# State space tables of the second layer, emitted step by step over both stages of the first MLP

## The chip, the cores and the metric

One Trainium2 chip, 8 NeuronCores; each core computes one element of the batch (a sequence of 2048 tokens of width 1024), with no exchange between cores. A core has TensorE (PE, matmuls into PSUM, 8 banks of 128 x 512 f32), VectorE (DVE), ScalarE (ACT), GpSimd (POOL) and SyncE (SP); here the last two mostly issue DMAs. The metric is the device time of the slowest core, in microseconds.

## What is computed

Two layers, each a token mixer of four branches (one is a state space model, SSM) and an MLP, then a norm:

```python
for l in range(DEPTH):                                  # DEPTH = 2
    h = rmsnorm(x, norm1_g[l]) * (1.0 + sc1) + sh1
    z = h @ w_in[l]
    yb = ssm_mixer(zs, ssm_lam_re[l], ...)              # complex diagonal, both directions
    ...
    x = x + g1 * (merged @ w_out[l])
    h2 = rmsnorm(x, norm2_g[l]) * (1.0 + sc2) + sh2
    f = jnp.square(jax.nn.relu(h2 @ w_ff1[l])) @ w_ff2[l]
    x = x + g2 * f
return rmsnorm(x, final_g)
```

The SSM is computed in blocks of 8 tokens with tables that depend on its parameters alone: input maps (BT), output maps (C), the kernel within a block (K), and sines and cosines of angles. For layer 0 they are made at the start; for layer 1 during the MLP of layer 0, and stored to DRAM.

## The kernel before

Each engine has a program of its own, in which the order of the work is written out by hand. Between engines stand semaphores: `Flag.mark` counts an event, `P.wait_ge(flag, event)` waits for it. Stages end with `join`, where each engine waits for all others.

**The MLP** runs over four parts p = 0 to 3. p // 2 is the half of the tokens (1024), p % 2 the half of the hidden width (2048). A part has two stages. In the first (f1), for g = 0 to 31 of the part, PE computes 8 matmuls into bank `2 + g % 3` (L917), ACT squares it into `fsq[g % 2]` (L1328), DVE multiplies by "greater than 0" into `f1` (L1838). PE waits for DVE's g - 3, ACT for DVE's g - 2. In the second (w2, loop over o, 16 per part) PE computes 16 matmuls into bank `5 + o % 2` (L928) and DVE adds the result to x (L1849); PE waits for DVE's o - 2. RMS norms of the next tokens stand at o = 18 and 23, inside the w2 stage of p = 1 (`pe_rms`, L541; `act_rms_*`, L958 to L973; `dve_rms`, L1371). Weights come through POOL's queue: f1's four loads of a part into two buffers (L1987), w2's eight into three (L1992), each issued when its buffer's last reader is done. So the first two f1 loads of the next part follow directly on the load for di = 7, which waits for the w2 group o = 9. Behind p = 2's last w2 load stands one of 1 MB for the next layer (`win`, L1995).

**The tables** of the second layer are made in quarters q = p. A quarter has 13 steps s, and step s is called on PE, ACT and DVE behind the o-th group of the w2 stage, o % 16 = s:

- `dve_prep` s = 0: 11 small operations (scaled copies of B and C, `bb`), s = 1, 2: three operations each on 128 x 1024 elements that make `bx` (L1515, L1484, L1522); s = 3 to 6: three each for the C tables (L1534, L1484, L1536); s = 7: two small ones that make K (L1543, L1544) from `banks[1]`; s = 8 to 12: for four units u, four operations on 256 elements (L1555), then one on 1024 (L1548), between them ACT's rounding.
- `pe_prep` s = 3 to 6: four matmuls each that turn `bx` into banks 1 and 7 (L575); s = 6 also 24 small ones for K (L581 to L583).
- `act_prep` s = 3 to 6: two evictions each into `BTo` (L1098); s = 8 to 12: rounding of unit u (L1112), then its sine (L1106). The buffers `angs` lie over `BTo`, so the first sine waits until BT is stored (`bt_out`), and that of unit u waits for the store of unit u - 2 (`ang_out`).
- `sp_prep` on SP's queue, in this order: C table (s = 4, L2038), C table, inputs of the next quarter, BT (s = 6, L2045), 15 small stores of K (s = 7, L2049), a store of 256 KB per unit (s = 9 to 12, L2053).

Parameters of the SSM for the whole layer (`act_params`, `dve_params`, two parts each) stand ahead of ACT's g = 4 and 10 and of DVE's g = 7 and 14, in p = 0.

Of the kernel before, what the change touches and what calls it, by code (L numbers as in the profile page):

```python
# [10 lines left out]
AF = mybir.ActivationFunctionType  # L11
# [337 lines left out]
def emit_program(table):  # L349
# [14 lines left out]
    with ExitStack() as st:  # L364
# [195 lines left out]
        def pe_prep(P, l, q, s):  # L560
# [326 lines left out]
        def pe_program(pe):  # L887
# [9 lines left out]
            for l in range(DEPTH):  # L897
# [8 lines left out]
                for p in range(4):  # L906
                    hf = p // 2
                    for fc in range(16):
                        fi = p * 4 + fc // 4
                        P.wait_ge(w1_in[fi % 2], l, fi)  # L910
                        for t2 in range(2):
# [6 lines left out]
                            mm.then_inc(f_mm.sem, f_mm.mark(l, "f1", g))  # L918
                    for do in range(8):
                        di = p * 8 + do  # L920
                        P.wait_ge(w2_in[di % 3], l, di)
                        for t2 in range(2):
# [11 lines left out]
                            if l + 1 < DEPTH and o % 16 < 13:  # L934
                                pe_prep(P, l + 1, p, o % 16)
# [151 lines left out]
        def act_prep(P, l, q, s):  # L1087
# [11 lines left out]
            if s >= 9:  # L1099
                u = 4 * q + s - 9  # L1100
                P.wait_ge(a_fr, l, u)
                if u % 4 < 2:
                    P.wait_ge(bt_out, l, q)
                else:
                    P.wait_ge(ang_out[u % 2], l, u - 2)
                act.activation(out=B.angs[u % 2], in_=B.tv[1], func=AF.Sin, scale=B.turnsc[:, u % 2:u % 2 + 1]).then_inc(a_sin.sem, a_sin.mark(l, u))  # L1106
            if 8 <= s < 12:
                u = 4 * q + s - 8
                P.wait_ge(a_tx, l, u)
                if u % 4 > 0:  # L1110
                    P.wait_ge(a_sin, l, u - 1)
                act.activation(out=B.tv[1], in_=B.tv[0], func=AF.Identity, bias=B.magicc[:, 0:1]).then_inc(a_ta.sem, a_ta.mark(l, u))  # L1112
# [183 lines left out]
        def act_program(act):  # L1296
# [11 lines left out]
            for l in range(DEPTH):  # L1308
# [12 lines left out]
                for p in range(4):  # L1321
                    for g in range(p * 32, p * 32 + 32):
# [3 lines left out]
                        if l + 1 < DEPTH and g in (4, 10):  # L1326
                            act_params(P, l + 1, g // 10)
                        act.activation(out=B.fsq[g % 2], in_=banks[2 + g % 3], func=AF.Square).then_inc(f_act.sem, f_act.mark(l, g))  # L1328
                    if p == 1:
                        P.wait_ge(f_mm, l, "f1", 63)  # L1330
                        act_rms_sq(P, l, 1, 2, B.f_rms)
                    for o in range(p * 16, p * 16 + 16):
# [7 lines left out]
                        if l + 1 < DEPTH and o % 16 < 13:  # L1340
                            act_prep(P, l + 1, p, o % 16)
# [136 lines left out]
        def dve_prep(P, l, q, s):  # L1478

# [6 lines left out]
            if s == 0:  # L1486
# [8 lines left out]
                tt_(B.dm, B.ident[:, 112:128].unsqueeze(1).to_broadcast([128, 8, 16]), B.ssd[:, q * 8:q * 8 + 8].unsqueeze(2).to_broadcast([128, 8, 16]), ALU.mult)  # L1495
                then(dve.tensor_scalar(out=SB[:, 1], in0=SB[:, 1], scalar1=B.signs[:, 0:1], scalar2=None, op0=ALU.mult))
                frb, fib = [f.rearrange("p (d n) -> p d n", d=2)[:, :, q * 8:q * 8 + 8].unsqueeze(3).to_broadcast([128, 2, 8, 16]) for f in (B.fre, B.fim)]
# [4 lines left out]
                tt_(tmp, b1, fib, ALU.mult)  # L1502
                tt_(B.bb[0], b0, frb, ALU.mult)
                tt_(B.bb[0], B.bb[0], tmp, ALU.add)
                tt_(tmp, b0, fib, ALU.mult)
                tt_(B.bb[1], b1, frb, ALU.mult)
                tt_(B.bb[1], B.bb[1], tmp, ALU.subtract)
            elif s < 3:
# [6 lines left out]
                dve.tensor_tensor(out=tv[0], in0=prb, in1=b1, op=ALU.mult).then_inc(a_dve.sem, a_dve.mark(l, q, s, "m"))  # L1515
                tt_(tv[1], pib, b2, ALU.mult)
                if q > 0:
# [6 lines left out]
                P.wait_ge(a_bx, l, q) if d == 1 else P.wait_ge(a_bx, l, q, 0)  # L1524
            elif s < 7:
# [8 lines left out]
                dve.tensor_tensor(out=tv[0], in0=prb, in1=c1 if w == 0 else c2, op=ALU.mult).then_inc(a_dve.sem, a_dve.mark(l, q, s, "m"))  # L1534
                tt_(tv[1], pib, c2 if w == 0 else c1, ALU.mult)
                dve.tensor_tensor(out=B.Cst[w][:, d * 8:d * 8 + 8].rearrange("p n (i h) -> p n i h", i=8), in0=tv[0], in1=tv[1], op=ALU.add if w == 0 else ALU.subtract).then_inc(a_c.sem, a_c.mark(l, q, w, d))  # L1536
                P.wait_ge(a_c, l, q, w, d)
            elif s == 7:
# [4 lines left out]
                dve.tensor_tensor(out=B.kst[0], in0=B.dm, in1=bank[:, :, 0, :], op=ALU.add).then_inc(a_k.sem, a_k.mark(l, q, 0))  # L1543
                dve.tensor_copy(out=B.kst[1][0:112], in_=bank[0:112, :, 1, :]).then_inc(a_k.sem, a_k.mark(l, q))  # L1544
            if s >= 9:
                u = 4 * q + s - 9
                P.wait_ge(a_ta, l, u)
                dve.scalar_tensor_tensor(out=B.tv[1], in0=B.tv[1], scalar=MAGIC, in1=B.tv[0], op0=ALU.subtract, op1=ALU.subtract).then_inc(a_fr.sem, a_fr.mark(l, u))  # L1548
            if 8 <= s < 12:
                u = 4 * q + s - 8  # L1550
                n0 = (u % 2) * 32 + (u // 2) * 4
                if u % 4 > 0:
                    P.wait_ge(a_fr, l, u - 1)
                for g in range(4):
                    tx = dve.tensor_scalar(out=B.tv[0][:, g * 256:(g + 1) * 256], in0=B.iot, scalar1=B.phi8[:, n0 + g:n0 + g + 1], scalar2=B.quarter[:, 0:1], op0=ALU.mult, op1=ALU.add)  # L1555
                    tx.then_inc(a_tx.sem, a_tx.mark(l, u) if g == 3 else a_tx.mark(l, u, g))
# [237 lines left out]
        def dve_program(dve):  # L1794
# [26 lines left out]
            for l in range(DEPTH):  # L1821
# [8 lines left out]
                for p in range(4):  # L1830
                    for g in range(p * 32, p * 32 + 32):
# [4 lines left out]
                        if l + 1 < DEPTH and g in (7, 14):  # L1836
                            dve_params(P, l + 1, g // 14)
                        dve.scalar_tensor_tensor(out=B.f1[:, fc, t2 * 512:(t2 + 1) * 512], in0=banks[2 + g % 3], scalar=0.0, in1=B.fsq[g % 2], op0=ALU.is_gt, op1=ALU.mult).then_inc(  # L1838
                            f_dve.sem, f_dve.mark(l, "f1", g))
                    for o in range(p * 16, p * 16 + 16):  # L1840
# [10 lines left out]
                        if l + 1 < DEPTH and o % 16 < 13:  # L1851
                            dve_prep(P, l + 1, p, o % 16)
# [256 lines left out]
        def sp_program(sp):  # L2109
# [35 lines left out]
            for l in range(DEPTH):  # L2145
# [75 lines left out]
                if l + 1 < DEPTH:  # L2221
# [5 lines left out]
                    for s in range(52):  # L2227
                        sp_prep(P, l + 1, s // 13, s % 13)
# [127 lines left out]
```

## Time and profile before

| | us |
|---|---|
| three runs | 3007.41, 3154.55, 3157.47 (median 3154.55) |
| the profiled execution | 3007.91 |
| its span, slowest core (core 1) | 3006.4 |
| spans of the eight cores | 2986.2 to 3006.4 |

The page's first part, busy time of each engine, its share of the span and its instructions, and the slices of the span, in which a digit is a busy share in tenths:

```profile
PE 2528.5 (84%) x11853; PEld 1142.5 (38%) x11853; DVE 1597.8 (53%) x2064; ACT 1214.8 (40%) x1674; POOL 337.7 (11%) x551
...
PE   4458878999989879888797789888899979999983
...
PEclk8778889999999979999898898999999979999996
```

A slice is 75 us. The first MLP lies in slices 14 to 21, the second in 33 to 38. PEclk is the clock that TensorE was granted, in tenths of full speed.

### The profile page before, as it was taken

Reading aid. Unit: us, or ns where it says so; the run is one execution under the profiler, and the core shown is the slowest. Engines: PE = TensorE matmul, PEld = TensorE weight load, DVE = VectorE, ACT = ScalarE, POOL = GpSimd, SP = SyncE. Lnnn points to the kernel's source line nnn. Section 1 sums busy time; section 2 is a strip of 40 time slices with the busy share of each in tenths; the row PEclk is TensorE's granted clock in tenths of the full one; section 3 lists DMA queues with packets and bytes.
Section 4 is the critical chain, followed back from the end, with each engine's and each line's share of the span. In section 5 each row is a group of like instructions: output and inputs, shape, how many; then the busy total and the mean of one; then the engine's idle time right before and its main releaser. Section 6 shows DMA issues by size and latency. Waiting matters only on the chain.

```text
span 3006.4 us, 36195 instructions; the slowest of 8 cores (2986.2 to 3006.4 us)
## 1 busy us (share of the span) xinstructions
PE 2528.5 (84%) x11853; PEld 1142.5 (38%) x11853; DVE 1597.8 (53%) x2064; ACT 1214.8 (40%) x1674; POOL 337.7 (11%) x551
## 2 busy tenths in 40 slices
PE   4458878999989879888797789888899979999983
PEld 2223443334323324333343245433334424444432
DVE  5377757577634346373545366556675432333323
ACT  4656644566511141243124455466662131321203
POOL 1151010222223000000000001000000000000000
PEclk8778889999999979999898898999999979999996
DMA  9565562545465444443636765222323334334422
GB/s 251 173 145 136 149 157 56 146 110 135 115 174 154 121 73 86 78 89 68 121 58 144 174 153 133 57 44 61 68 38 81 93 77 77 71 63 78 85 39 109
DMA packets 173478, 318.84 MB, mean 106 GB/s; under 512 B 43816, under 2 KB 95856, under 8 KB 167152
## 3 DMA queue, kind: packets, MB, share of 16 engines
q0 software_dynamic: 62720, 159.68, 28.7%
q1 hardware_dynamic: 108272, 152.65, 17.3%
q10 hardware_dynamic: 2304, 4.20, 0.4%
q8 instruction: 101, 1.65, 0.2%
q14 instruction: 81, 0.66, 0.1%
HBM read 359.08 MB, written 70.35 MB: 143 GB/s over the span
## 4 chain that ended last, share of the span: by engine, by line
PE 61%; DVE 14%; DMA 8%; ACT 8%; issue 6%; SPq 2%; DVEq 0%; POOL 0%; ACTq 0%; POOLq 0%
PE ps L917 15%; PE ps L835 12%; PE ps L928 10%; PE ps L851 5%; PE ps L819 4%; PE ps L884 3%; PE ps L805 2%; DMA arena<-x 2%; PE ps L680 2%; DMA angscr<-arena 2%; DMA arena<-adaw 2%; DVE arena L1371 2%; ACT arena L973 1%; PE ps L684 1%; DVE arena L1484 1%
## 5 line engine op out<-in xcount | busy, mean ns | idle before, releaser
L928 PE MATMUL ps<-arena 128*128 128x512 bf16 x2048 | 467.7, 389 | 46.7 <-DVE arena L1849 46.6
L835 PE MATMUL ps<-arena 128*128 128x512 bf16 x2048 | 494.3, 384 | 5.1 <-DMA arena<-wbr 5.1
L917 PE MATMUL ps<-arena 128*128 128x512 bf16 x2048 | 455.3, 385 | 27.0 <-ACT arena L973 15.9
L1328 ACT ACTIVATE arena<-ps 128x512 f32<-128x512 f32 x256 | 153.3, 599 | 450.0 <-PE ps L917 435.2
L1838 DVE SCALAR_TENSOR_TENSOR arena<-ps,arena 128x512 bf16<-128x512 f32 x256 | 176.9, 692 | 276.7 <-ACT arena L1328 276.6
L928 PEld LDWEIGHTS ps<-arena 128*128 128x128 bf16 x2048 | 202.5, 100 | 303.7 <-issue 78.5
L1195 ACT ACTIVATE arena<-ps,arena 128x512 f32<-128x512 f32 x256 | 175.3, 689 | 344.4 <-PE ps L835 344.2
L917 PEld LDWEIGHTS ps<-arena 128*128 128x128 bf16 x2048 | 200.7, 98 | 281.5 <-issue 45.9
L835 PEld LDWEIGHTS ps<-arena 128*128 128x128 bf16 x2048 | 198.9, 98 | 269.9 <-issue 43.7
L851 PE MATMUL ps<-arena 128*128 128x512 bf16 x1024 | 265.5, 381 | 0.0
L1652 DVE SCALAR_TENSOR_TENSOR arena<-arena,ps 128x512 f32<-128x512 f32 x192 | 131.6, 685 | 246.2 <-PE ps L851 208.8
L1849 DVE SCALAR_TENSOR_TENSOR arena<-ps,arena 128x512 f32<-128x512 f32 x128 | 95.7, 751 | 215.6 <-PE ps L928 211.5
L851 PEld LDWEIGHTS ps<-arena 128*128 128x128 bf16 x1024 | 98.9, 98 | 131.8 <-issue 15.6
L1371 DVE SCALAR_TENSOR_TENSOR arena<-arena 128x512 f32<-128x512 f32 x128 | 90.9, 751 | 94.4 <-ACT arena L967 48.3
L819 PE MATMUL ps<-arena 128*128 128x512 bf16 x512 | 120.9, 378 | 1.3 <-DVE arena L1676 0.4
L884 PE MATMUL ps<-arena 128*128 128x512 bf16 x512 | 111.2, 378 | 1.6 <-DMA arena<-wout 1.6
L1890 POOL DMA_DIRECT2D arena<-adaw x160 | 85.9, 552 | 222.8 <-PE ps L805 187.7
L1879 POOL DMA_DIRECT2D arena<-wgate x64 | 34.7, 543 | 660.0 <-PE ps L851 660.0
L1648 DVE SCALAR_TENSOR_TENSOR arena<-arena,ps 128x512 f32<-128x512 f32 x64 | 44.5, 695 | 118.7 <-PE ps L851 97.6
L958 ACT ACTIVATE arena<-arena 128x4096 bf16<-128x4096 f32 x16 | 57.9, 3617 | 119.8 <-DVEq L495 62.8
L1242 ACT ACTIVATE arena<-ps,arena 128x512 f32<-128x512 f32 x128 | 86.4, 687 | 48.0 <-DVE arena L1748 35.7
L594 PE MATMUL ps<-arena 128*128 128x512 bf16 x256 | 70.3, 440 | 37.6 <-ACT arena L980 26.8
(223 smaller groups left out, 3323.2 us busy)
## 6 DMA issues: line engine op xcount, KB each, us to landing
arena<-adaw POOLq DMA_DIRECT2D x160, 256.0 KB, 4.4
arena<-wff POOLq DMA_DIRECT2D x32, 1024.0 KB, 11.1
arena<-wff POOLq DMA_DIRECT2D x64, 512.0 KB, 7.2
xscr<-arena SPq DMA_DIRECT2D x8, 2048.0 KB, 17.2
arena<-angscr SPq DMA_DIRECT2D x128, 128.0 KB, 5.1
arena<-wgate POOLq DMA_DIRECT2D x64, 256.0 KB, 3.9
arena<-xscr SPq DMA_DIRECT2D x16, 1024.0 KB, 6.2
arena<-win POOLq DMA_DIRECT2D x8, 1024.0 KB, 19.5
```

Source lines behind the costliest of these rows:

```text
L819: mm = pe.matmul(bank, lhsT=B.wlr[part][:, kc, :], rhs=B.hT[:, kc, tt * 512:(tt + 1) * 512], start=kc == 0, stop=kc == 7)
L835: mm = pe.matmul(gate_bank(t), lhsT=B.wgb[w % 2][:, kc, :], rhs=B.hT[:, kc, tt * 512:(tt + 1) * 512], start=kc == 0, stop=kc == 7)
L851: mm = pe.matmul(proj_bank(t), lhsT=B.wbb[w % 2][:, kc, :], rhs=rhs[:, tt * 512:(tt + 1) * 512], start=kc == 0, stop=kc == 3)
L884: mm = pe.matmul(banks[(4, 5, 2, 0)[i % 4]], lhsT=B.wob[do % 2][:, kc, :], rhs=B.mrg[kc][:, tt * 512:(tt + 1) * 512], start=kc == 0, stop= ...
L917: mm = pe.matmul(banks[2 + g % 3], lhsT=B.w1b[fi % 2][:, kc, fc % 4 * 128:(fc % 4 + 1) * 128], rhs=B.h2[:, kc, t2 * 512:(t2 + 1) * 512], s ...
L928: mm = pe.matmul(banks[5 + o % 2], lhsT=B.w2b[di % 3][:, fc, :], rhs=B.f1[:, fc, t2 * 512:(t2 + 1) * 512], start=fc == 0, stop=fc == 15)
L1195: P.e.activation(out=B.sgt[t % 3], in_=gate_bank(t), func=AF.Tanh, bias=B.pcol[l][:, R_BG + k * 8 + dch:R_BG + k * 8 + dch + 1], scale=0.5 ...
L1328: act.activation(out=B.fsq[g % 2], in_=banks[2 + g % 3], func=AF.Square).then_inc(f_act.sem, f_act.mark(l, g))
L1371: dve.scalar_tensor_tensor(out=R.tmp[c % 2], in0=B.xT[:, c, sl], scalar=B.modA[l][:, a:a + 1], in1=R.rt[tt % len(R.rt)], op0=ALU.mult, op1 ...
L1652: dve.scalar_tensor_tensor(out=B.mtmp[b], in0=B.sgt[t % 3], scalar=1.0, in1=proj_bank(t), op0=ALU.add, op1=ALU.mult).then_inc(m_prod.sem, ...
L1838: dve.scalar_tensor_tensor(out=B.f1[:, fc, t2 * 512:(t2 + 1) * 512], in0=banks[2 + g % 3], scalar=0.0, in1=B.fsq[g % 2], op0=ALU.is_gt, op ...
L1849: dve.scalar_tensor_tensor(out=B.xT[:, do, sl], in0=banks[5 + o % 2], scalar=B.modt[l][:, 40 + do:41 + do], in1=B.xT[:, do, sl], op0=ALU.m ...
```

## The change

The 13 steps of a quarter were called whole, in the w2 stage. Now:

- `dve_prep` becomes a generator `dve_prep_parts` that yields after each instruction; `dve_late_prep` strings the parts of s = 0 to 6 and the angles of four units together, 53 in all, and `late_prep_parts(p, k)` says how many are emitted at point k: k = 0 to 31 behind f1's g, k = 32 to 47 behind w2's o. s = 7 (K) stands behind o % 16 = 3.
- the turning matmuls and their evictions move behind g = 25, 27, 29, 31, PE's matmuls for K (now s = 7 for layer 1) behind o % 16 = 0.
- ACT's roundings and sines are called at k = 38, 39, 41, 42, 44, 45, 47, 48, the last one after the part.
- the parameters move to g = 2 and 6 on ACT and g = 4 and 9 on DVE.
- SP's list holds the same DMAs in the same order.

```diff
-            if s == 6:
+            if s == (6 if l == 0 else 7):
                 P.wait_ge(a_c1, l, q)
...
                             mm.then_inc(f_mm.sem, f_mm.mark(l, "f1", g))
+                            if l + 1 < DEPTH and g % 32 in (25, 27, 29, 31):
+                                pe_prep(P, l + 1, p, (g % 32 - 25) // 2 + 3)
...
-                            if l + 1 < DEPTH and o % 16 < 13:
-                                pe_prep(P, l + 1, p, o % 16)
+                            if l + 1 < DEPTH and o % 16 == 0:
+                                pe_prep(P, l + 1, p, 7)
...
+        def act_late_sine(P, l, u):
+            q = u // 4
+            P.wait_ge(a_fr, l, u)
+            if u % 4 >= 2:
+                P.wait_ge(ang_out[u % 2], l, u - 2)
+            else:
+                P.wait_ge(bt_out, l, q)
+            P.e.activation(out=B.angs[u % 2], in_=B.tv[1], func=AF.Sin, scale=B.turnsc[:, u % 2:u % 2 + 1]).then_inc(a_sin.sem, a_sin.mark(l, u))
+
+        def act_late_near(P, l, u):
+            P.wait_ge(a_tx, l, u)
+            if u % 4 > 0:
+                P.wait_ge(a_sin, l, u - 1)
+            P.e.activation(out=B.tv[1], in_=B.tv[0], func=AF.Identity, bias=B.magicc[:, 0:1]).then_inc(a_ta.sem, a_ta.mark(l, u))
+
+        def act_late_angles(P, l, p, k):
+
+            at = k - 36
+            if at % 3 == 2 and 0 <= at // 3 < 4:
+                act_late_near(P, l, 4 * p + at // 3)
+            if at % 3 == 0 and 1 <= at // 3 < 5:
+                act_late_sine(P, l, 4 * p + at // 3 - 1)
...
-                        if l + 1 < DEPTH and g in (4, 10):
-                            act_params(P, l + 1, g // 10)
+                        if l + 1 < DEPTH and g in (2, 6):
+                            act_params(P, l + 1, g // 6)
                         act.activation(out=B.fsq[g % 2], in_=banks[2 + g % 3], func=AF.Square).then_inc(f_act.sem, f_act.mark(l, g))
+                        if l + 1 < DEPTH and g % 32 in (25, 27, 29, 31):
+                            act_prep(P, l + 1, p, (g % 32 - 25) // 2 + 3)
...
-                        if l + 1 < DEPTH and o % 16 < 13:
-                            act_prep(P, l + 1, p, o % 16)
+                        if l + 1 < DEPTH:
+                            act_late_angles(P, l + 1, p, 32 + o % 16)
+                    if l + 1 < DEPTH:
+                        act_late_angles(P, l + 1, p, 48)
...
+        def dve_late_angle(P, l, u):
+
+            n0 = (u % 2) * 32 + (u // 2) * 4
+            if u % 4 > 0:
+                P.wait_ge(a_fr, l, u - 1)
+            for g in range(4):
+                tx = P.e.tensor_scalar(out=B.tv[0][:, g * 256:(g + 1) * 256], in0=B.iot, scalar1=B.phi8[:, n0 + g:n0 + g + 1], scalar2=B.quarter[:, 0:1], op0=ALU.mult, op1=ALU.add)
+                tx.then_inc(a_tx.sem, a_tx.mark(l, u) if g == 3 else a_tx.mark(l, u, g))
+                yield
+            yield
+            P.wait_ge(a_ta, l, u)
+            P.e.scalar_tensor_tensor(out=B.tv[1], in0=B.tv[1], scalar=MAGIC, in1=B.tv[0], op0=ALU.subtract, op1=ALU.subtract).then_inc(a_fr.sem, a_fr.mark(l, u))
+            yield
+
+        def dve_late_prep(P, l, q):
+
+            for s in range(7):
+                yield from dve_prep_parts(P, l, q, s)
+            for u in range(4 * q, 4 * q + 4):
+                yield from dve_late_angle(P, l, u)
+
+        def late_prep_parts(p, k):
+
+            if k >= 36:
+                return 2
+            if p == 0:
+                return {15: 1, 32: 2, 33: 2, 34: 2, 35: 1}.get(k, 2 if 10 <= k < 15 else 1 if k >= 16 and k % 3 != 0 else 0)
+            return 2 if k < 5 or k == 34 else 1 if k == 5 or 32 <= k else (k + 1) % 2 if k >= 6 else 0
...
-                        if l + 1 < DEPTH and g in (7, 14):
-                            dve_params(P, l + 1, g // 14)
+                        if l + 1 < DEPTH and g in (4, 9):
+                            dve_params(P, l + 1, g // 9)
...
+                        if l + 1 < DEPTH:
+                            for _ in range(late_prep_parts(p, g % 32)):
+                                next(prep)
...
-                        if l + 1 < DEPTH and o % 16 < 13:
-                            dve_prep(P, l + 1, p, o % 16)
+                        if l + 1 < DEPTH:
+                            for _ in range(late_prep_parts(p, 32 + o % 16)):
+                                next(prep)
+                            if o % 16 == 3:
+                                dve_prep(P, l + 1, p, 7)
...
-                    for s in range(52):
-                        sp_prep(P, l + 1, s // 13, s % 13)
+                    for q in range(4):
+                        for s in (4, 6, 7, 9, 10, 11, 12):
+                            sp_prep(P, l + 1, q, s)
```

## Rows read from the trace of the kernel before

**Rows 1.** Chain of waits, first MLP: start us, duration us, what, count
```profile
1042.27 3.63 ACT arena L958
...
1142.29 13.88 PE ps L928 x64
...
1222.18 55.25 PE ps L917 x256
...
1366.24 55.25 PE ps L917 x256
...
1506.13 55.25 PE ps L917 x256
...
1628.08 0.75 DVE arena L1849
```

**Rows 2.** Chain of waits, second MLP, same columns
```profile
2427.48 3.63 ACT arena L958
...
2511.80 55.25 PE ps L928 x256
...
2567.05 55.25 PE ps L917 x256
...
2690.31 55.25 PE ps L917 x256
...
2911.50 0.75 DVE arena L1849
```

**Rows 3.** Who waited for whom, TensorE, first MLP: us in total, times, longest
```profile
PE ps L928 <- DVE arena L1849: 40.2, 8, 15.7
```

**Rows 4.** Groups of instructions, VectorE and ScalarE: count, busy us, mean ns, idle before
```profile
L1484 DVE TENSOR_TENSOR arena<-arena 128x1024 f32<-128x1024 f32 x24 | 29.3, 1219 | 0.0
...
L1555 DVE TENSOR_SCALAR arena<-arena 128x256 f32<-128x256 f32 x64 | 22.2, 411 | 1.3
...
L1328 ACT ACTIVATE arena<-ps 128x512 f32<-128x512 f32 x128 | 76.5, 599 | 169.2 <-PE ps L917 156.1 <-DVE arena L1838 13.1
...
L1098 ACT ACTIVATE arena<-ps 128x384 bf16<-128x384 f32 x32 | 14.0, 490 | 105.5 <-PE ps L575 105.5
...
L1838 DVE SCALAR_TENSOR_TENSOR arena<-ps,arena 128x512 bf16<-128x512 f32 x256 | 176.9, 692 | 276.7 <-ACT arena L1328 276.6
```

**Rows 5.** Timeline of TensorE at p = 3: start us, us, engine, line, count
```profile
1586.72 0.49 PE L575 MATMUL ps<-arena 128*128 128x192 bf16 x4
...
1587.06 3.61 PE L928 MATMUL ps<-arena 128*128 128x512 bf16 x16
...
1595.35 0.17 PE L581 MATMUL ps<-arena 128*128 128x16 bf16 x1 [0.57 <-ACT arena L1098]
...
1596.17 1.02 PE L928 MATMUL ps<-arena 128*128 128x512 bf16 x4
```

**Rows 6.** Timeline of TensorE, parameters at p = 0; in brackets idle before
```profile
1091.41 6.77 PE L917 MATMUL ps<-arena 128*128 128x512 bf16 x24 [3.50 <-DVE arena L1838]
...
1101.05 8.75 PE L917 MATMUL ps<-arena 128*128 128x512 bf16 x32 [2.87 <-DVE arena L1838]
...
1114.55 27.75 PE L917 MATMUL ps<-arena 128*128 128x512 bf16 x120 [4.74 <-DVE arena L1838]
```

**Rows 7.** Landing times of the BT stores (first) and the angle stores (second)
```profile
DMA to landing us min/median/max: 9.5/9.9/10.8
...
DMA to landing us min/median/max: 2.0/2.5/22.6
```

**Rows 8.** Timeline, weight loads and the sine that waits, p = 1, 2
```profile
1335.97 1.07 POOL L1987 DMA_DIRECT2D arena<-wff  x2
...
1356.80 1.15 ACT L1106 ACTIVATE arena<-arena 128x1024 bf16<-128x1024 f32 x1 [11.88 <-DMA angscr<-arena]
...
1467.72 0.90 POOL L1995 DMA_DIRECT2D arena<-win  x1
...
1496.64 1.15 ACT L1106 ACTIVATE arena<-arena 128x1024 bf16<-128x1024 f32 x1 [18.38 <-DMA angscr<-arena]
```

More of the change, by code:

```diff
@@ L1478, in dve_prep, with dve_prep_parts @@
         def dve_prep(P, l, q, s):
+            for _ in dve_prep_parts(P, l, q, s):
+                pass
+        def dve_prep_parts(P, l, q, s):
             dve = P.e
@@ L1502, in dve_prep @@
                 tt_(tmp, b1, fib, ALU.mult)
+                yield
                 tt_(B.bb[0], b0, frb, ALU.mult)
+                yield
                 tt_(B.bb[0], B.bb[0], tmp, ALU.add)
+                yield
                 tt_(tmp, b0, fib, ALU.mult)
+                yield
                 tt_(B.bb[1], b1, frb, ALU.mult)
+                yield
                 tt_(B.bb[1], B.bb[1], tmp, ALU.subtract)
+                yield
             elif s < 3:
@@ L1515, in dve_prep @@
                 dve.tensor_tensor(out=tv[0], in0=prb, in1=b1, op=ALU.mult).then_inc(a_dve.sem, a_dve.mark(l, q, s, "m"))
+                yield
                 tt_(tv[1], pib, b2, ALU.mult)
+                yield
                 if q > 0:
@@ L1524, in dve_prep @@
                 P.wait_ge(a_bx, l, q) if d == 1 else P.wait_ge(a_bx, l, q, 0)
+                yield
             elif s < 7:
@@ L1534, in dve_prep @@
                 dve.tensor_tensor(out=tv[0], in0=prb, in1=c1 if w == 0 else c2, op=ALU.mult).then_inc(a_dve.sem, a_dve.mark(l, q, s, "m"))
+                yield
                 tt_(tv[1], pib, c2 if w == 0 else c1, ALU.mult)
+                yield
                 dve.tensor_tensor(out=B.Cst[w][:, d * 8:d * 8 + 8].rearrange("p n (i h) -> p n i h", i=8), in0=tv[0], in1=tv[1], op=ALU.add if w == 0 else ALU.subtract).then_inc(a_c.sem, a_c.mark(l, q, w, d))
                 P.wait_ge(a_c, l, q, w, d)
+                yield
             elif s == 7:
@@ L1543, in dve_prep @@
                 dve.tensor_tensor(out=B.kst[0], in0=B.dm, in1=bank[:, :, 0, :], op=ALU.add).then_inc(a_k.sem, a_k.mark(l, q, 0))
+                yield
                 dve.tensor_copy(out=B.kst[1][0:112], in_=bank[0:112, :, 1, :]).then_inc(a_k.sem, a_k.mark(l, q))
[L1545 to L1556, printed above, removed]
+                yield
+        def dve_late_angle(P, l, u):
[5 more added lines that the diff above has]
+                tx.then_inc(a_tx.sem, a_tx.mark(l, u) if g == 3 else a_tx.mark(l, u, g))
+                yield
+            yield
+            P.wait_ge(a_ta, l, u)
+            P.e.scalar_tensor_tensor(out=B.tv[1], in0=B.tv[1], scalar=MAGIC, in1=B.tv[0], op0=ALU.subtract, op1=ALU.subtract).then_inc(a_fr.sem, a_fr.mark(l, u))
+            yield
+        def dve_late_prep(P, l, q):
[9 more added lines that the diff above has]
+            return 2 if k < 5 or k == 34 else 1 if k == 5 or 32 <= k else (k + 1) % 2 if k >= 6 else 0
         def dve_mix(P, l):
@@ L1830, in dve_program @@
                 for p in range(4):
+                    prep = dve_late_prep(P, l + 1, p)
                     for g in range(p * 32, p * 32 + 32):
```

16 lines of the change are left out of this document (2 added, 14 removed).

## The prediction

> **What bounds the kernel now.** The page's first line gives the span, 3006.4 us, of the slowest of eight cores that lie within 1% of each other; no core needs an account of its own. I then read the chain of waits, in order of time, for the first MLP, where the change is, and for the second MLP, which computes the same shapes without any preparation of tables. The first runs from the squares at 1042.27 us to the last update of x at 1628.08 + 0.75, that is 586.6 us [rows 1]. The second runs from 2427.48 to 2912.25, or 484.8 us [rows 2]. So the tables cost 101.8 us, and this is the pot the change draws from.
>
> The same two groups say where it lies. Call T the time since a second-product stage (w2) began; a w2 stage without tables takes 55.3 us (2511.80 to 2567.05). Norm and first-product stage (f1) of p = 0: 1142.29 - 1042.27 = 100.0 against 84.3, excess 15.7. w2 of p = 0: 1222.18 - 1142.29 = 79.9 against 55.25, excess 24.6. f1 of p = 1, 2, 3: 55.25 each, no excess. w2 of p = 1: 1277.43 to 1366.24 = 88.8 against 2622.30 to 2690.31 = 68.0 (both hold two norms), excess 20.8. w2 of p = 2: 1421.49 to 1506.13 = 84.6, excess 29.4. w2 of p = 3: 1561.38 to 1628.83 = 67.5 against 221.9 - 3 x 55.25 = 56.2, excess 11.3. Sum 101.8, of which 86.1 in the w2 stages.
>
> TensorE sets the pace everywhere here. In w2 it stands for VectorE's update of x (40.2 us in 8 waits [rows 3]), because three table operations of about 1.2 us stand between one update and the next: 3.66 + 0.75 us against the 3.45 us that a group of 16 matmuls takes, and there are only two banks. Later in the stage the whole chain VectorE, ScalarE, VectorE waits for a store (below).
>
> **The change part by part.** *1. Table work of VectorE, spread out.* Nothing is added or removed: 53 steps per quarter, of 0.4 or 1.2 us [rows 4]. Of these 24 now stand in f1 (p > 0: 11 small ones by g = 5, then 13 large, one at every other g; p = 0: 11 small at g = 10 to 15, then 11 large, two in three g) and the rest in w2. f1 has room: TensorE makes a bank in 55.25 / 32 = 1.73 us; VectorE needs 0.69 for it. With one large step in two g that is 2 x 0.69 + 1.22 + gaps of about 0.2 = 2.8 against 3.45; with two in three 2.07 + 2.44 + 0.3 = 4.8 against 5.18; two small ones per g 0.69 + 0.82 + 0.2 = 1.7 against 1.73. There are three banks, and VectorE's result for bank g is wanted 2 x 1.73 us after the group's end, while square and product take 0.60 + 0.69 + 0.15 = 1.45, so 2.0 us are spare, more than one large step. Cost nothing; if that cover is gone, a step is exposed with its 1.2 us (rival D). In w2 at most two large steps follow an update: 0.75 + 2.44 + 0.1 = 3.3 against 3.45, with 2.7 us spare through the second bank. That removes the VectorE stalls of w2.
>
> *2. TensorE's own part.* Four turning matmuls hold it 1587.06 - 1586.72 = 0.34 us, the 24 small ones 1596.17 - 1595.35 = 0.82 us [rows 5]. Per quarter 4 x 0.34 + 0.82 = 2.2, over four 8.7 us. They stay on the path, in f1 after g = 25, 27, 29, 31 and behind the first w2 group. Their inputs are there: the last one, bx, is VectorE's 17th step, at g = 16 (p = 0: g = 23). ScalarE's two evictions of 0.49 us (1.0 us a pair [rows 4]) fit beside a square in 1.73 + 0.7 us.
>
> *3. Parameters of p = 0.* Now three stalls of 3.50, 2.87 and 4.74 us [rows 6], and after each one the matmuls run slow: 24 in 6.77 us where 5.18 is normal, 32 in 8.75 instead of 6.90, 120 in 27.75 instead of 25.9, so some 1.7 us more per stall. 11.1 + 5.3 = 16.4 explains the excess of 15.7. Moved to g = 2/4/6/9 the same operations meet the same pipeline. ScalarE's block at g = 6 no longer waits for the end of group 10 but starts as the stalled bank comes free, inside the time of slow matmuls; I give it half of its 2.87. New value 14, bounds 11 and 18.
>
> *4. The angles and their stores.* These stay in w2, one step pair per update from k = 36 on. SP's order is unchanged: C table, next inputs, BT, 15 K stores, then the angles, each DMA behind the one before. In time: last C step at T = 17, BT leaves at 18 and takes 9.5 to 10.8 us [rows 7], landing by 29; the first sine (it overwrites BT) is due at 27 to 29: hidden, since its next user comes 7 us later. The K stores go out from about 18 to 28. First angle store leaves at 30 and takes 2 to 3 us alone. Then comes the burst: at the end of group 9 (T = 36) POOL issues the next p's two f1 weight loads. In the kernel before they left at 1335.97 and the waiting sine could go at 1356.80, 20.8 us later; with the 1 MB of win in front, for p = 2, from 1467.7 to 1496.64, 28.9 us [rows 8]; a store that takes 2.5 took up to 22.6 [rows 7]. The second angle store leaves at T = 39, inside the burst, and lands at T = 57 (p = 0, 1) or, with less left in SP's queue than before, at 62 to 65 (p = 2). Sine 3 waits for it, and is otherwise ready at T = 58. So p = 0 costs nothing, with about 1 us to spare. At p = 1 two norms lengthen the stage by 12.7 us and move the sines and the burst alike: nothing again, 1 us for VectorE's two steps between norm and update. At p = 2 sine 3 ends at about 64 to 66; behind it on ScalarE stands the first square of p = 3, which then gives its bank 1.4 us later, at 65.5 to 67.5, where TensorE wants it at 56.1 + 3 x 1.73 = 61.3. Stall 5, plus 1.7 of slow matmuls: 6.5 (bounds 0 and 9). p = 3 has no burst, but a tail: after the last update (0.75) come the last VectorE step 1.22, the sine 1.15, a store of 2.5 and gaps, and SP joins only when it has landed, where today it lands before the last update. Cost 5.2 (bounds 4 and 8).
>
> On queues the Trainium skill (DMA: Bandwidth & Descriptors, "Queues, rings and completion order") says that each DMA engine takes packets from its queues in turn. By that a 256 KB store would pass through the burst early, and the 6.5 us would be nothing. The landing of up to 22.6 us [rows 7] speaks against it here.
>
> *Sum.* Second MLP 484.8 + TensorE's part 8.7 + parameters 14 + p = 1 1 + p = 2 6.5 + tail 5.2 = 520.2 us against 586.6. Gain 66; against the profiled execution's 3007.9 us that is 2942 us, or 2.2% less. The runs shown have one at 3007.41 and two near 3155; the profiled execution stands with the first, 4.6% below the median 3154.55, and my number is of its kind.
>
> **The rivals.** *A, stores late at every boundary.* If the burst holds the store 29 us at each p and not only for p = 2, sine 3 ends at 66 instead of 59 twice more, 6.5 us each, and if the first store slips into the burst too, sine 2 and the last VectorE step go with it, 3 us more each: 13 to 19 us, 2955 to 2961. For it: the spare time is 1 us only. Against: 20.8 in [rows 8], and less traffic ahead of it.
>
> *B, stores and loads take turns in the burst*, so that a store of 2.5 us lands in some 5 and sine 3 is never late: the 6.5 us fall away, 2936. For it only the 2.5 us median [rows 7], of stores outside a burst; against it both waits in [rows 8]. (It is the rule of the Trainium skill named above.)
>
> *C, small leaks in f1.* One to three cold restarts of 1.7 us per f1 stage, from p = 0's small steps that start right behind the parameters, or evictions ahead of a square, with 1 to 2 us of waiting each: 4 x 2 x 3 = 24 us, 2966. For it: 1.7 against 1.73 us leaves no reserve. Against: a bank's 2.0 us.
>
> *D, VectorE becomes the bound of f1: slower.* About 50 large steps now lie in f1. If each one stopped TensorE for its 1.2 us and a slow restart of 1.7, 145 us would be lost, 79 more than the gain: 3087. It decides from about 43 of the 50 on for slower by 2%, and from 23 on there is no gain. Against it: 2.8 of 3.45 us in use; for it: f1 runs without a break today, so no row shows it with a second load.
>
> *E, the change does not do what it says.* The 40.2 us of waits for the update of x include one of 15.7 us [rows 3], longer than any three table steps: it came through the stores. If such waits stay in w2 and only the rest of these 40.2 us comes back, the gain is 24 us: 2984. Against it: with K and C steps done by k = 35 the angles start no later than before and have a whole update between them.
>
> **How the numbers follow.** The forecast (2932 to 2952) 0.43; A 0.20; B 0.10; C 0.15; D 0.04; E 0.08. 2% is 60 us, so the line lies at 2948, close to the forecast: of its 0.43 I count 0.37 as faster, and B with it. That makes faster 0.47, same 0.49, slower 0.04 (2% is about what a measurement of this kernel can tell from none). The range goes from B with cheap parameters (2925) to C with part of E (2982).
>
> **What would show it.** Right: w2 stages of 57 to 58 us (p = 0, 2), f1 stages of 56.5 to 57, the waits of matmuls for the update of x gone but for the norms, granted clock 1.00 in all of them. At the start of p = 3 a wait of TensorE of about 5 us that ends with the sine, whose own wait ends with an angle store; a last store landing some 5 us after the last update. Wrong: waits of TensorE for the product of f1 beyond the three of the parameters (C, D), sine waits at the starts of p = 1 and 2 (A), no late store at p = 2 (B), waits in w2 that remain (E). The forecast fails if the excess over the second MLP is not 30 to 45 us.

## The result and the profile after

The changed kernel took 2936.32 us in the median of four runs (2931.91 to 3122.32). Against the kernel before the ratio is 0.9765, with a 95% interval of 0.9732 to 0.9797: faster by 2.35%, or 71 us. Some executions of either kernel have a die at a lower clock and are 5 to 6% longer; they are left out of every ratio here, and the two of the kernel before near 3155 us are by their time of that kind, so that 3007.9 and not the median 3154.55 is the time to compare with.

The chain of waits of the changed kernel (slowest core, core 4; start us, duration us, what, count) shows the whole first MLP:

```profile
1036.80 3.63 ACT arena L960
...
1135.76 3.45 PE ps L930 x16
...
1191.83 44.89 PE ps L917 x208
1236.72 0.33 PE ps L575 x4
1237.05 3.45 PE ps L917 x16
...
1248.40 3.45 PE ps L930 x16
...
1318.68 44.89 PE ps L917 x208
...
1375.25 3.45 PE ps L930 x16
...
1412.55 20.41 DMA arena<-wff
1432.96 0.14 issue
1433.09 45.05 PE ps L917 x208
...
1489.83 3.45 PE ps L930 x16
...
1548.10 1.16 ACT arena L1109
1549.32 2.04 DMA angscr<-arena
1551.58 3.63 ACT arena L960
```

L930 is now w2's matmul, L1909 the update of x, L1895 f1's product, L1339 the square, L1109 the sine. The last update of x starts at 1546.07 and ends at 1546.82. The stages, beside those of [rows 1] and of the second MLP [rows 2]:

| stage | before | second MLP, no tables | after |
|---|---|---|---|
| norm and f1, p = 0 | 100.0 | 84.3 | 99.0 |
| w2, p = 0 | 79.9 | 55.3 | 56.1 |
| f1, p = 1, 2 | 55.3 | 55.3 | 56.6 |
| w2, p = 1 | 88.8 | 68.0 | 70.3 |
| w2, p = 2, to the first matmul of p = 3 | 84.6 | 55.3 | 57.8 |
| f1, p = 3 | 55.3 | 55.3 | 56.7 |
| w2, p = 3, to the end of the update | 67.5 | 56.2 | 57.0 |
| to the next layer's squares | 0.3 | | 4.8 |
| sum | 586.8 | | 514.8 |

The gain lies in the w2 stages, 79.6 us of it, and 8.5 are given back: TensorE's turning matmuls now stand in f1 (1.3 to 1.4 us in each of p = 1, 2, 3), and SP's last store comes after the last update (4.5). The first row gives the remaining 1.0.

Busy time, count, granted clock, DMA share and GB/s of TensorE in the four w2 stages, before and after:

```profile
1142.30:1222.20 79.90, 64.35 (x297) 0.87 0.51 101
1277.40:1366.20 88.80, 66.16 (x314) 0.88 0.45 91
1421.50:1506.10 84.60, 62.49 (x297) 0.88 0.60 108
1561.40:1628.80 67.40, 60.82 (x296) 0.95 0.38 84
```

```profile
1135.80:1191.80 56.00, 56.00 (x281) 1.00 0.74 139
1248.40:1318.70 70.30, 62.32 (x298) 0.95 0.54 103
1375.30:1433.10 57.80, 56.03 (x281) 1.00 0.74 129
1489.80:1546.80 57.00, 56.09 (x281) 1.00 0.43 85
```

Where TensorE no longer stops, its clock stays at full speed, so some 7 of the 24 us in the first of these stages (64.35 us busy, now 56.00, of which 1.3 are the 16 turning matmuls that went to f1) are matmuls that ran at a lower clock before. Who waited for whom on TensorE in the first MLP of the changed kernel (us, times, longest), where [rows 3] stood:

```profile
PE ps L917 <- ACT arena L975: 8.3, 2, 5.5
PE ps L917 <- DVE arena L1895: 8.2, 2, 4.7
PE ps L930 <- DVE arena L1909: 8.0, 2, 5.7
PE ps L917 <- DMA arena<-wff: 1.8, 1, 1.8
```

The first and third are the norms', the second the parameters', the fourth is new and stands at the start of p = 3. The 40.2 us for the update of x have shrunk to the 8.0 us behind the norms, which the second MLP has too (6.4).

To compare kernels below I use one more measure: the time of the first MLP on each core, from its first squares on ScalarE to the first squares of the next layer, and of this the median over the eight cores. It was 585.4 us before and is 512.6 after, 72.8 less, and a second profile of the changed kernel (e10 below) gave 514.4, where the whole time of the slowest core moves by 10 and more. On core 4, for example, the layer 1 mixer took 805.9 us in the profiled execution, where the eight cores' median is 795.6; this is most of what sets core 4's span of 2937.1 apart.

### The profile page after: what moved, and what is told of

It is laid out like the page before. It is cut to its first block, busy times and chain, and to the rows that moved or that the text cites. A ratio compares the mean times of both kernels' runs of the same rounds, so it can differ in the third digit from the quotient of the medians.

```text
span 2937.1 us, 36195 instructions; the slowest of 8 cores (2906.3 to 2937.1 us)
## 1 busy us (share of the span) xinstructions
PE 2510.1 (85%) x11853; PEld 1140.6 (39%) x11853; DVE 1591.3 (54%) x2064; ACT 1211.3 (41%) x1674; POOL 337.7 (11%) x551
## 4 chain that ended last, share of the span: by engine, by line
PE 67%; DVE 11%; ACT 8%; DMA 7%; issue 6%; SPq 0%; DVEq 0%; POOL 0%; ACTq 0%; POOLq 0%
PE ps L917 15%; PE ps L930 14%; PE ps L835 12%; PE ps L851 5%; PE ps L819 4%; PE ps L884 3%; DMA arena<-x 2%; PE ps L805 2%; PE ps L680 2%; DVE arena L1386 2%; PE ps L684 2%; ACT arena L975 1%; DVE arena L1679 1%; DMA arena<-adaw 1%; PE ps L594 1%
## 5 line engine op out<-in xcount | busy, mean ns | idle before, releaser
L930 PE MATMUL ps<-arena 128*128 128x512 bf16 x2048 | 450.7, 381 | 14.4 <-DVE arena L1909 14.4
L1339 ACT ACTIVATE arena<-ps 128x512 f32<-128x512 f32 x256 | 152.7, 598 | 421.5 <-PE ps L917 381.9
L930 PEld LDWEIGHTS ps<-arena 128*128 128x128 bf16 x2048 | 199.6, 98 | 260.8 <-issue 23.6
L1895 DVE SCALAR_TENSOR_TENSOR arena<-ps,arena 128x512 bf16<-128x512 f32 x256 | 176.7, 691 | 208.7 <-ACT arena L1339 201.1
L1909 DVE SCALAR_TENSOR_TENSOR arena<-ps,arena 128x512 f32<-128x512 f32 x128 | 96.0, 752 | 270.0 <-PE ps L930 269.8
L1386 DVE SCALAR_TENSOR_TENSOR arena<-arena 128x512 f32<-128x512 f32 x128 | 90.7, 750 | 103.5 <-ACT arena L969 55.3
```

The costliest lines, as they stand in the source:

```text
L930: mm = pe.matmul(banks[5 + o % 2], lhsT=B.w2b[di % 3][:, fc, :], rhs=B.f1[:, fc, t2 * 512:(t2 + 1) * 512], start=fc == 0, stop=fc == 15)
L1386: dve.scalar_tensor_tensor(out=R.tmp[c % 2], in0=B.xT[:, c, sl], scalar=B.modA[l][:, a:a + 1], in1=R.rt[tt % len(R.rt)], op0=ALU.mult, op1 ...
```

## The experiments

**1. What the tables cost before: late stores or three steps in a row?** In the kernel before, the angles of a quarter get four buffers instead of two; the fourth lies in free space behind `fsq`.

```diff
-    B.angs = [B.BTo...[:, i * 1024:(i + 1) * 1024] for i in range(2)]
+    B.angs = [B.BTo...[:, i * 1024:(i + 1) * 1024] for i in range(3)]
...
-                if u % 4 < 2:
-                    P.wait_ge(bt_out, l, q)
-                else:
-                    P.wait_ge(ang_out[u % 2], l, u - 2)
+                P.wait_ge(bt_out, l, q)
```

> The kernel before, with four buffers for the angles of a quarter instead of two, so that no sine waits for a store of angles; everything else as before. Question: how much of the 101.8 us came through the stores, how much through VectorE's three steps in a row. My theory: both. TensorE's long waits behind late stores (8.3, about 8 and 15.7 us, each with 1.7 us of slow matmuls) go, the short ones behind three steps stay: the first MLP falls from 585 to 548 to 556 us, the whole by 1.0 to 1.3%. Rival 'stores alone': the MLP falls to about 520, the kernel by 2.2%. Rival 'VectorE's bursts alone': no change within 5 us.

Measured: first MLP 549.3 us, 36.1 less; ratio to the kernel before 0.9923 (0.9861 to 0.9984). TensorE's waits (core 1), first the turning matmuls' in the kernel before, then both here:

```profile
PE ps L575 <- DVE arena L1522: 23.4, 4, 9.5
```

```profile
PE ps L575 <- DVE arena L1519: 23.5, 4, 9.5
PE ps L928 <- DVE arena L1846: 9.5, 4, 4.0
```

As expected by the theory of both causes: of the 40 us behind the update of x 30 are gone, and with them the slow matmuls; the 23.5 us in which the turning matmuls wait for `bx` stay, and with them the rest of the w2 excess. The stores were a good third of the 101.8 us. The other 65.7 are by difference VectorE's blocks, the 15.7 of the parameters' stage and TensorE's own 8.7 among them. Either rival alone is out. The ratio, 0.8% less, is short of the 1.0 to 1.3% expected: on cores 4 and 5 the first MLP took 560.7 and 563.9 us, at a granted clock of 0.91 over their spans.

**2. Is it the stage or the step by step order?** In the changed kernel the large steps of f1 come three at a time.

```diff
-            return 2 if k < 5 or k == 34 else 1 if k == 5 or 32 <= k else (k + 1) % 2 if k >= 6 else 0
+            return 2 if k < 5 or k == 34 else 1 if k == 5 or 32 <= k else {8: 3, 14: 3, 20: 3, 26: 3, 30: 1}.get(k, 0)
```

> The changed kernel; for p = 1 to 3 the 13 large VectorE steps of the first stage are emitted three at a time (behind g = 8, 14, 20, 26, and one behind g = 30) instead of one behind every other g. Same work in the same stage. Theory of 2.0 us to spare per bank: three steps with their gaps are 3.9 us, the next bank's result comes 0.9 us late, so each of 12 clusters costs 0.9 us and up to 1.7 us of slow matmuls: 11 to 31 us slower than the changed kernel. Rival 'only the stage matters, the step by step order does not': no change.

Measured: first MLP 526.6 us, 14.0 more. Waits, and one cluster in the timeline (core 1):

```profile
PE ps L917 <- DVE arena L1895: 19.3, 15, 4.7
```

```profile
1213.06 1.23 DVE L1554 TENSOR_TENSOR arena<-arena 128x1024 bf16<-128x1024 f32 x1
1214.46 1.29 DVE L1895 SCALAR_TENSOR_TENSOR arena<-ps,arena 128x512 bf16<-128x512 f32 x2 [0.17 <-DVE arena L1554]
1215.24 0.60 ACT L1339 ACTIVATE arena<-ps 128x512 f32<-128x512 f32 x1 [1.90 <-DVE arena L1895]
1215.29 7.07 PE L917 MATMUL ps<-arena 128*128 128x512 bf16 x32 [0.97 <-DVE arena L1895]
```

Fifteen waits instead of three. Of the twelve new ones eight stop TensorE for 0.97 or 0.98 us, one for 1.32 and the last of each part for 0.32, against 0.9 expected, 10.1 us in all. The three f1 stages are 12.2 us longer (60.5, 60.8 and 60.6 against 56.6), and a wait for a weight at p = 3 adds 1.3. The 2.0 us to spare per bank are thus borne out. The 32 matmuls behind the wait took 7.07 us, where 6.91 is normal: 0.16 us more, and not the 1.7 us per cluster that I had allowed at most.

**3. The parameters' place.** Back at g = 4/10 and 7/14, the tables of p = 0 following at g = 15.

```diff
-                        if l + 1 < DEPTH and g in (4, 9):
-                            dve_params(P, l + 1, g // 9)
+                        if l + 1 < DEPTH and g in (7, 14):
+                            dve_params(P, l + 1, g // 14)
...
-            return {15: 1, 32: 2, 33: 2, 34: 2, 35: 1}.get(k, 2 if 10 <= k < 15 else ...)
+            return {15: 3, 16: 3, 17: 3, 18: 2, 32: 2, 33: 2, 34: 2, 35: 2}.get(k, 1 if 19 <= k < 29 else 0)
```

> The changed kernel with the parameters back at g = 4 and 10 (ScalarE) and 7 and 14 (VectorE); to make room, the table steps of p = 0 in the first stage start at g = 15 and stand closer. Theory: moving them was worth about half of one stall, 1 to 3 us, so norm and first stage of p = 0 take 100 to 102 us instead of 99.0. Rival: the place is worth nothing, 99; rival that the dense steps right behind them leak: over 104.

Measured: first MLP 520.6 us, 8.0 more; on core 1 norm and f1 of p = 0 took 1045.03 to 1149.73 = 104.7 us, where the changed kernel takes 99.0 on core 4 and 98.5 on core 1. The waits for the product of f1 are 10.6 us in 3, as before. A wait stands in it that the changed kernel does not have:

```profile
PE ps L575 <- DVE arena L1554: 2.5, 1, 2.5
```

The turning matmuls wait for `bx`, which is late since the tables begin at g = 15, and the 16 matmuls behind it took 5.14 us instead of 3.45. These 4.2 us belong to my edit; some 1.5 to 2 us remain for the place itself. So moving the parameters mattered for the room that it left to the tables, more than for its own stalls. My 100 to 102 us missed; the bracket "over 104" was named for a leak and fits.

**4. Is the new wait for a weight the 1 MB load's?** It goes from the end of p = 2 to the end of p = 3.

```diff
-                    if p == 2 and l + 1 < DEPTH:
+                    if p == 3 and l + 1 < DEPTH:
                         P.wait_ge(r_sum, l, 1, 3)
```

> The changed kernel with the 1 MB load of the next layer's first weight taken from the end of p = 2 to the end of p = 3, so that nothing stands ahead of the two weight loads for p = 3. Theory: the 1.8 us that TensorE waits for a weight at the start of p = 3 come from that load, and go: the first MLP is 1.5 to 3 us shorter; the second angle store of that quarter lands earlier too. Rival: the wait is the two loads' own, and stays. If the load now holds the last store at the end of p = 3, the MLP gets longer by up to 5 us.

Measured: first MLP 513.2 us, ratio 0.9741 (0.9689 to 0.9792). The wait for a weight is on no core; in the changed kernel it was on core 4 alone in the first profile, 1.8 us, and on five cores in the second, 1.0 to 2.7 us. So the cause is right. The median core gains nothing against 512.6 and 1.2 us against the second profile's 514.4, less than the 1.5 to 3 expected.

**5. What held the stores in the kernel before?** There the 15 K stores of q = 0 to 2 go behind the four angle stores.

```diff
-                    for s in range(52):
-                        sp_prep(P, l + 1, s // 13, s % 13)
+                    for q in range(4):
+                        for s in (4, 6, 9, 10, 11, 12, 7) if q < 3 else (4, 6, 7, 9, 10, 11, 12):
+                            sp_prep(P, l + 1, q, s)
```

> The kernel before, with the 15 K stores of each of the first three quarters moved on SP's queue from ahead of the four angle stores to behind them. Question: what held the angle stores of the kernel before for up to 22.6 us. Theory 'small packets ahead': the loads in the burst and SP's queue take turns packet by packet, and the many small packets of the K stores ahead of an angle store each wait for a turn; with them behind, the waits of ScalarE for angle stores (42 us) fall below 10 us and the first MLP goes from 585 to about 550, as with four angle buffers. Rival 'a burst holds every store until it is over' (the prediction's): the waits and the 585 stay.

Measured: first MLP 554.4 us, 31.0 less than the kernel before, by the order of DMAs alone; ratio 0.9932 (0.9895 to 0.997), that is 0.7% less. ScalarE's waits for angle stores over the first MLP and the landing times of the angle stores of p = 2 (core 1), first of the kernel before, then here:

```profile
ACT arena L1106 <- DMA angscr<-arena: 42.3, 3, 18.4
...
DMA to landing us min/median/max: 2.0/11.2/22.6
```

```profile
ACT arena L1106 <- DMA angscr<-arena: 18.9, 4, 5.9
...
DMA to landing us min/median/max: 4.8/9.5/12.2
```

The burst was the same, and no store was held until its end: the first angle store left 6.8 us into the burst (1455.24, `win` at 1448.48), nearly as in the kernel before (1473.96, `win` at 1467.72), and the sine that waits for it started at 1462.81, 7.6 us later, where it started 22.7 us later before. So the prediction's reading of [rows 7] and [rows 8] falls: a 256 KB store passes through the burst in 8 to 12 us. What made it late was the small packets ahead of it on its own queue. In the 28 us from the burst's start SP's queue moved 1.34 MB in 3056 packets in the kernel before, and here 2.00 MB in 1378 packets in 27 us. In the kernel before the K stores issued into the burst of p = 2 took up to 22.2 us to land (core 1); here, behind the angles, they took 1.5 to 4.1. I had expected the waits to fall below 10 us; at 18.9 the stores' own 8 to 12 us remain, since the next sine but one follows after 8.

**6. The same, put back into the changed kernel.** The K stores of q = 0 to 2 behind the first angle store.

```diff
-                        for s in (4, 6, 7, 9, 10, 11, 12):
+                        for s in (4, 6, 9, 7, 10, 11, 12) if q < 3 else (4, 6, 7, 9, 10, 11, 12):
```

> The changed kernel, with the 15 K stores of the first three quarters issued behind the first angle store, so that they fall into the burst of weight loads. Theory 'small packets ahead': they take 20 us and more there, the second angle store leaves late and lands at about 62 us of the stage, the last sine waits, and the first square of the next part behind it: 3 to 7 us at each of three starts, first MLP 522 to 534 us instead of 512.6. Rival 'the burst alone sets when a store lands': no change, 512 to 514, since the burst is where it was.

Measured: first MLP 513.3 us, no change; the 522 to 534 that I expected missed. This does not decide between the two. At p = 0 and 2 SP had issued most of the K stores before the burst began (1170.95 to 1178.9, the burst at 1177.7, core 0). At p = 1 they did fall into it, and landed in up to 15.5 us (core 1; first here, then the last six of the fifteen in the changed kernel, where all fifteen landed within 5.1):

```profile
DMA to landing us min/median/max: 1.5/13.1/15.5
```

```profile
DMA to landing us min/median/max: 2.0/3.2/3.7
```

yet the second angle store, ready at 1302.6 and issued at 1313.37 behind them, landed within 6.2 us, and sine 3 needs its buffer only at 1322.26: nobody waited. At p = 0 the slowest angle store took 11.2 to 17.1 us on the eight cores, against 10.4 to 13.5 in the changed kernel. What it shows is how much room the change gives to a late store: on the changed kernel the sines come 10.4 us apart (three updates), before it was 4.

**7. The tail.** In p = 3 the tables come closer in f1, and angles and sines three groups earlier.

```diff
-            at = k - 36
+            at = k - (33 if p == 3 else 36)
...
+            if p == 3:
+                return 2 if k < 5 or 33 <= k < 45 else 1 if k == 5 or (6 <= k < 32 and k % 3 != 2) else 0
```

> The changed kernel; in p = 3 the large steps of the first stage are emitted two in three g instead of one in two, and the angles and sines stand three groups earlier, so that the last angle store leaves some 10 us before the last update of x. Theory: the 4.8 us between last update and the next layer's first square are the wait for that store, and vanish: first MLP about 508 us instead of 512.6, nothing else moves since VectorE has 4.8 of 5.18 us in use. Rival 'VectorE full': new waits of TensorE in the first stage of p = 3, MLP 512 or more.

Measured: first MLP 509.8 us, 2.8 less; ratio 0.9806 (0.9729 to 0.9883). The tail is gone, as the chain of core 1 shows, last update to next squares:

```profile
1539.67 0.75 DVE arena L1911
1540.43 0.06 DVEq L495
1540.68 3.63 ACT arena L960
```

Part of the 4.8 us may have been taken back by the wait for a weight at p = 3, here 0.6 to 2.0 us on five of the eight cores, though the second profile of the changed kernel has it on as many; against that one's 514.4 the gain is 4.6. TensorE's waits for the product of f1 are 8.2 to 10.5 us in 2 or 3 on each core, as in the changed kernel. The ratio cannot show so small a gain.

**8. Where is VectorE the bound?** For p = 1 to 3, one large step behind every g from 6 to 23.

```diff
-            return 2 if k < 5 or k == 34 else 1 if k == 5 or 32 <= k else (k + 1) % 2 if k >= 6 else 0
+            return 2 if k < 5 else 1 if k < 24 else 0
```

> The changed kernel; for p = 1 to 3 the 18 large steps stand one behind every g from 6 to 23. This asks from where on VectorE is the bound. It then needs 0.69 + 1.22 + 0.2 = 2.1 us per g against TensorE's 1.73. Theory: 18 x 0.37 = 6.7 us of backlog less 2.0 to spare, 4.7 us of waits per part plus up to 3 us of slow matmuls: MLP 527 to 536 us, 14 to 23 more than the changed kernel. Rival 'three banks hide it': under 5 us more.

Measured: first MLP 519.2 us, 6.6 more, 2.2 per part; ratio 0.979 (0.9712 to 0.9869). On core 1 the three f1 stages took 58.2, 58.1 and 58.4 us against 56.6, 1.6 per part. Expected were 14 to 23 in all: too much. The timeline of VectorE (core 1):

```profile
1230.37 1.22 DVE L1567 TENSOR_TENSOR arena<-arena 128x1024 f32<-128x1024 f32 x1
...
1234.10 1.22 DVE L1571 TENSOR_TENSOR arena<-arena 128x1024 bf16<-128x1024 f32 x1
...
1236.09 1.22 DVE L1567 TENSOR_TENSOR arena<-arena 128x1024 f32<-128x1024 f32 x1
```

Three rounds of product and large step take 5.72 us, 1.91 each in the mean and not 2.1: two of them take 2.0 us, and one, in which the product starts before the large step has ended, 1.73. The backlog is then 18 x (1.91 - 1.73) = 3.2 us less 2.0, or 1.2 of the 1.6 to 2.2 measured, with the granted clock at 1.00. So VectorE is the bound from here on, and softly: with one large step behind every g, twice as dense as in the change, what rival D feared costs some 2 us per part.

**9. All together, with the parameters spread too.** Beside the edits of experiments 4 and 7, the parameters are emitted one to three instructions at a time on VectorE and in five pieces on ScalarE (g = 0, 4, 6, 7 and 9), and the turning matmuls of p = 0 stand behind g = 28 to 31.

```diff
+        def late_params_parts(g):
+            return {1: 2, 2: 2, 3: 3, 4: 2, 5: 2, 10: 1, 11: 2, 12: 3, 13: 2, 14: 3, 15: 3, 16: 1}.get(g, 0)
...
+            if g == 4:
...
-            return {15: 1, 32: 2, 33: 2, 34: 2, 35: 1}.get(k, 2 if 10 <= k < 15 else 1 if k >= 16 and k % 3 != 0 else 0)
+            return {16: 1}.get(k, 2 if 17 <= k < 22 or k >= 32 else 1 if k >= 22 else 0)
```

> The changed kernel with three things more: the earlier angles of p = 3 (as in e7), the later win load (as in e4), and the parameters of p = 0 no longer emitted in two blocks but, like the tables, two or three instructions behind each g from 0 to 16 on VectorE and in five pieces on ScalarE; the table steps of p = 0 follow from g = 16, the turning matmuls of p = 0 stand behind g = 28 to 31. Theory: the three stalls of the parameters (10.5 us and some 3 us of slow matmuls) go, of which ScalarE's table load may keep 1 to 2; the tail of 4.8 goes and no wait for a weight takes its place. Norm and first stage of p = 0: 87 to 90 us instead of 99.0; first MLP 496 to 500 us instead of 512.6; the kernel 0.4 to 0.6% faster than the changed one. Rival 'no room in the first stage of p = 0': VectorE's waits return elsewhere in it, stage over 95 us.

Beside it, on the same chip, ran the changed kernel again:

> The changed kernel itself once more, beside e9, for a comparison on one chip: first MLP 511 to 515 us, 0.976 of the kernel before.

Measured: first MLP 498.2 us here, 514.4 for the changed kernel, whose ratio to the kernel before was 0.9789 (0.9772 to 0.9807) this time. The comparable runs of this version took 2920.04 and 2918.19 us, those of the changed kernel beside it 2949.84, 2939.07 and 2942.44: 24.7 us between the means, 0.8%, with no interval to go with it. The first MLP accounts for 16.2 of them, 0.55%, within the 0.4 to 0.6% expected; the rest is not explained. Norm and first stage of p = 0, chain of core 1:

```profile
1038.63 3.63 ACT arena L963
...
1067.42 39.83 PE ps L920 x176
...
1126.19 3.45 PE ps L933 x16
```

That is 87.6 us against 99.0, 3.3 over the second MLP's 84.3, with 22 groups of f1 in one piece. One wait is left, 1.9 us of the turning matmuls for `bx`. So the parameters' stalls were worth some 11 us, which with the tail's 4.8 makes the 16.2, and this is the fastest version.

## Why the prediction was right or wrong

*The pot and its place.* Right: the difference between the two MLPs was the right measure. What the change left over it is 514.8 - 484.8 = 30.0 us on core 4, at the lower edge of the 30 to 45 that I named; by the median core's 512.6 it is 27.8, just below. The reading of the pot had a hole: it named the 40.2 us in which TensorE waited for the update of x and not the 23.4 us in which the turning matmuls waited for `bx` (experiment 1). The change removed these too, since `bx` is made at g = 16 (p = 0: 23) and wanted at g = 25.

*The time.* 2942 forecast, 2936.32 measured in the median, inside 2925 to 2982; the gain 66 forecast, 71 measured in all and 72.0 in the first MLP (586.8 to 514.8). This holds in numbers of the profiled execution's kind only. Beside the median 3154.55 of the runs shown, 2942 would be a fall of 6.7%, nearly three times what the change does, and as a statement on that median it is wrong: the forecast should have stood on a base and a result of one kind, with the 2.2% as its main number.

*1, VectorE's steps cost nothing.* Right, and shown from both sides: w2 stages of 56.1 and f1 stages of 56.6 us at clock 1.00; 0.97 us of wait once three steps come together (experiment 2); 1.6 to 2.2 us per part at one per g (8). The gaps of 0.2 us in the sum were too large, 1.91 in the mean and not 2.1 us for the pair.

*2, TensorE's own part.* 8.7 us forecast; 4 x 0.33 in f1 (56.6 - 55.3) and 0.8 in w2 (56.1 - 55.3), 8.6 in all.

*3, the parameters.* 14 forecast; 99.0 - 84.3 less the 1.3 of turning matmuls is 13.3. That the block on ScalarE hides half its stall is shown only roughly (1.5 us in experiment 3).

*p = 1.* 1 us forecast; 70.3 - 68.0 - 0.8 = 1.5.

*4, the step that failed: p = 2.* I let the burst hold the second angle store until 62 to 65 us into the stage, so that sine 3 would hold the first square of p = 3: 6.5 us. Nothing of the kind came. The stores of that quarter landed in 5.7 to 12.3 us (core 4), and sine 3 followed on VectorE's step without a wait for a store:

```profile
1411.66 0.90 POOL L2058 DMA_DIRECT2D arena<-win  x1
1412.55 1.09 POOL L2050 DMA_DIRECT2D arena<-wff  x2
...
1432.10 1.22 DVE L1595 SCALAR_TENSOR_TENSOR arena<-arena 128x1024 f32<-128x1024 f32 x1
...
1433.46 1.15 ACT L1109 ACTIVATE arena<-arena 128x1024 bf16<-128x1024 f32 x1 [2.79 <-DVE arena L1595]
```

The 6.5 us measured 1.7 (57.8 - 55.3 - 0.8). They are a wait of 1.8 us for the weight itself, on core 4 alone; in the second profile of this kernel, e10, it stands on five cores with 1.0 to 2.7 us. With the w2 stage 27 us shorter the loads that leave at its group 9 were due just then. I had read 22.6 us as the burst's doing; experiment 5 puts it down to the K stores ahead on the same queue. I had even written that less traffic stood ahead of the store, but kept the old rows' 28.9 us. The rule of the Trainium skill that I set aside (DMA: Bandwidth & Descriptors, "Queues, rings and completion order") is that an engine takes packets from its queues in turn. The landing times agree with it: in the kernel before 15 K stores of 128 pieces of 32 bytes each stood ahead of the first angle store, and the store itself has 128 of 2 KB. The runs show what the order of the stores does; the turns themselves are in no row. Rival B, with 0.10, was the right one in this point. That its 2936 is also the measured median is partly luck: the three comparable runs lie at 2931.91 to 2939.01, and the first MLP differs by 1.8 us between two profiles of this kernel.

*The tail.* 5.2 forecast, 4.8 measured; experiment 7 removes it by moving the last store, so its cause is shown.

*The rivals.* A did not occur: no sine waited for an angle store at any start. C did not: TensorE's waits for the product are the parameters' alone. D did not. E did not. Its reason, that the long waits came through the stores, was true of a third of the pot (experiment 1), but the change cured them too, since the sines stand 10 us apart and the K stores leave before the burst.

*The chances.* Faster by over 2% had 0.47 against 0.49 for no clear change; the 5 us that I gave to the burst too much moved the forecast from 2937 to 2942, closer to the line at 2948. The interval 0.9732 to 0.9797 lies on the faster side of 2%; that of the second measurement, 0.9772 to 0.9807, reaches just over the line.

## What to carry to other kernels

Side work goes between the pieces of a paced loop one instruction at a time, with the spare time of a buffer (here 2.0 us) as the largest delay of the paced work allowed; a block that delays it 0.9 us more costs about that, 1.0 us, at each place. When a store is late, look at what stands ahead of it on its own queue, small packets above all, before blaming the traffic beside it: a new order of issues, with nothing else, gave 31 us. A forecast is a ratio, and names the run that it stands on.

## What was not expected of the hardware

Fifteen stores of 4 KB in 32-byte pieces took up to 22.2 us to land beside three 1 MB loads (core 1, p = 2, before) and 1.5 to 1.8 us when issued after the burst (experiment 5, core 1, p = 0), while a 256 KB store with no small ones ahead of it went through the same burst in about 10 (experiment 5). A stop of TensorE of 0.97 us cost the matmuls behind it 0.16 us (7.07 us for 32, where 6.91 is normal), stops of 3 to 5 us some 1.7 [rows 6]. VectorE begins some instructions before the one ahead has ended in the records: rounds of 0.69 and 1.22 us repeat in 1.73 to 2.0 us.
